# A decoder trunk with token mixers and product-key experts: linear-attention outputs, gathered-row sums and recurrent-unit gates reordered

## The edit

The linear attentions make the increments of chunks 0 to 2 first, in three banks, and then all outputs, in two banks in turns; each chunk's state has its own buffer, the first chunk's outputs use no state, and the last state is no longer made. The scans that stood behind each chunk follow the whole recurrence. VectorE adds the gathered row of a pick six blocks later (`LAG`), and GpSimd starts fetching these rows after the first block's coefficients are ready. The gate matmuls alternate between banks 6, 7 and 2, 3.

```diff
--- before.py
+++ after.py
@@ -54,6 +54,8 @@
 L_E2, L_QS2, L_KS2 = (L_E, L_KD), (L_QS, L_O), (L_KS, 93)
 D_QS2 = (L_QS, 97)
 B_SQ, B_ROOT = 89, 40
+L_STATES = (66, 52, 65)
+S_BANKS, O_BANKS = (2, 3, 5), (4, 2)
 B_Q, B_F, B_V = 89, 93, 97
 D_Q, D_K, D_F, D_V = 75, 79, 83, 85
 
@@ -88,6 +90,7 @@
 NG = 64
 N_GRAN = TD // NG
 VG = 8
+LAG = 6
 
 
 PC = {}
@@ -102,6 +105,7 @@
 SUM_BANK = 6
 LEV_BANKS = ((6, 7), (0, 1))
 TOK_BANKS = (0, 1, 6, 7)
+GATE_BANKS = (6, 2)
 N_IN = 44 + 8
 N_RING = N_IN + 16
 N_STREAM = N_RING + NB
@@ -565,11 +569,12 @@
                 sw = mem(SMALL * T + 768, SMALL * T + 1792).rearrange("p (g m) -> p g m", m=P)
                 for g in range(4):
                     t.take(xc_ready)
-                    if g:
+                    if g >= 2:
                         t.take(cgate_evac)
-                    pe.matmul(ps[:, 6, :], sw[:, g, :], pg(C_X + g), start=True, stop=True)
-                    t.tell(pe.matmul(ps[:, 7, :], sw[:, 4 + g, :], pg(C_X + g), start=True, stop=True), cgate_done)
-                t.take(cgate_evac)
+                    bk = GATE_BANKS[g % 2]
+                    pe.matmul(ps[:, bk, :], sw[:, g, :], pg(C_X + g), start=True, stop=True)
+                    t.tell(pe.matmul(ps[:, bk + 1, :], sw[:, 4 + g, :], pg(C_X + g), start=True, stop=True), cgate_done)
+                t.take(cgate_evac, 2)
 
             def level_systems(b):
                 return [(b, c) for c in range(NC)]
@@ -699,7 +704,7 @@
 
             def linear(qa, ka, va, qs2, beside=None, before=None):
                 qT, kT, QS, KS = pg3(qa, NH), pg3(ka, NH), pg3(L_QS, NH), pg3(L_KS, NH)
-                ATT, KD, S, V = pg3(L_ATT, NH), pg3(L_KD, NH), pg3(L_S, NH, C), pg3(va, NC)
+                ATT, KD, V = pg3(L_ATT, NH), pg3(L_KD, NH), pg3(va, NC)
                 t.take(la_ready)
                 for n in range(8):
                     a, b = (kT, qT) if n == 0 else (pg3(L_KS2[n % 2], NH), pg3(qs2[n % 2], NH))
@@ -720,18 +725,23 @@
                 transposes(KS)
                 if before:
                     before()
-                t.take(s_ready)
+                for c in range(NC - 1):
+                    for h in range(NH):
+                        ins = pe.matmul(ps[:, S_BANKS[c], h * C:(h + 1) * C], KD[:, h, c * C:(c + 1) * C], V[:, c, h * C:(h + 1) * C], start=True, stop=True)
+                    t.tell(ins, s_done)
                 for c in range(NC):
                     q = slice(c * C, (c + 1) * C)
+                    if c:
+                        t.take(s_ready)
+                    if c >= 2:
+                        t.take(o_used)
                     for h in range(NH):
-                        pe.matmul(ps[:, 4, h * C:(h + 1) * C], S[:, h, :], QS[:, h, q], start=True, stop=False)
-                        ins = pe.matmul(ps[:, 4, h * C:(h + 1) * C], V[:, c, h * C:(h + 1) * C], ATT[:, h, q], start=False, stop=True)
+                        at = ps[:, O_BANKS[c % 2], h * C:(h + 1) * C]
+                        if c:
+                            pe.matmul(at, pg3(L_STATES[c - 1], NH, C)[:, h, :], QS[:, h, q], start=True, stop=False)
+                        ins = pe.matmul(at, V[:, c, h * C:(h + 1) * C], ATT[:, h, q], start=c == 0, stop=True)
                     t.tell(ins, o_done)
-                    for h in range(NH):
-                        ins = pe.matmul(ps[:, 5, h * C:(h + 1) * C], KD[:, h, q], V[:, c, h * C:(h + 1) * C], start=True, stop=True)
-                    t.tell(ins, s_done)
-                    t.take(s_ready)
-                    t.take(o_used)
+                t.take(o_used, 2)
 
             def out_projection(l):
 
@@ -987,7 +997,7 @@
                         t.take(vn_done)
                         f(pg(A_VN), ps[:, 3, :], ACT.Copy, vn_ready)
                     t.take(o_done)
-                    f(pg3(o, NH)[:, :, q], ps[:, 4, :].rearrange("p (h t) -> p h t", h=NH), ACT.Copy, o_used)
+                    f(pg3(o, NH)[:, :, q], ps[:, 4 if delta else O_BANKS[c % 2], :].rearrange("p (h t) -> p h t", h=NH), ACT.Copy, o_used)
                     if beside:
                         beside(c)
 
@@ -1047,8 +1057,9 @@
                 a_evacs(0, 4)
                 for g in range(4):
                     t.take(cgate_done)
-                    f(pg(C_R + g), ps[:, 6, :], ACT.Sigmoid, bias=par("b_a", g))
-                    f(pg(C_I + g), ps[:, 7, :], ACT.Sigmoid, cgate_evac, bias=par("b_x", g))
+                    bk = GATE_BANKS[g % 2]
+                    f(pg(C_R + g), ps[:, bk, :], ACT.Sigmoid, bias=par("b_a", g))
+                    f(pg(C_I + g), ps[:, bk + 1, :], ACT.Sigmoid, cgate_evac, bias=par("b_x", g))
                 a_evacs(4, 8)
                 t.take(loga_ready)
                 f(pg(C_A, 4), pg(C_R, 4), ACT.Exp)
@@ -1106,7 +1117,7 @@
                 recurrence(A_V, True, lambda c: silus(YT + 12, c, c + 1))
                 t.take(la_lnin)
                 f(pg(B_F, 4), pg(B_F, 4), ACT.Ln, la_ln)
-                head_norm(A_V, D_Q, between=lambda: ahead(l, 41))
+                head_norm(A_V, D_Q, between=lambda: ahead(l, 42))
                 ahead(l, 43)
 
                 def d_queries(m):
@@ -1333,10 +1344,10 @@
                 for h in range(NH):
                     stt(S[:, h, :], S[:, h, :], col(h, c), ps[:, 5, h * C:(h + 1) * C], mul, add, s_ready if h == NH - 1 else None)
 
-            def linear(q, k, qs2, between=None, beside=None, behind=None):
+            def linear(q, k, qs2, between=None, beside=None):
 
                 tt_mask = ident.unsqueeze(1).broadcast_to([P, NC, C])
-                v(dve.memset(pg(L_S), 0.0), la_ready)
+                v(dve.memset(tmpc, 0.0), la_ready)
 
                 def diff(n):
 
@@ -1377,12 +1388,15 @@
                         beside(n - 1)
                         beside(n)
                 t.take(la_k)
-                v(dve.memset(pg(L_S), 0.0), s_ready)
-                v(dve.tensor_copy(glc.rearrange("p (h c) -> p h c", h=NH), pg3(L_B, NH)[:, :, C - 1::C]))
-                for c in range(NC):
-                    state_update(pg3(L_S, NH, C), lambda h, c: glc[:, h * NC + c:h * NC + c + 1], c)
-                    if behind:
-                        behind(c)
+                for c in range(NC - 1):
+                    t.take(s_done)
+                    new, u = pg3(L_STATES[c], NH, C), ps[:, S_BANKS[c], :]
+                    if c == 0:
+                        v(dve.tensor_copy(pg(L_STATES[0]), u), s_ready)
+                        continue
+                    for h in range(NH):
+                        stt(new[:, h, :], pg3(L_STATES[c - 1], NH, C)[:, h, :], pg3(L_B, NH)[:, h, (c + 1) * C - 1:(c + 1) * C],
+                            u[:, h * C:(h + 1) * C], mul, add, s_ready if h == NH - 1 else None)
 
             def scan_chunks(dst, src, data0):
                 for c in range(NC):
@@ -1515,6 +1529,14 @@
                 tt(coef, dots, weights, mul, coef_ready)
 
             def experts(l):
+                def add_got(p):
+
+                    s = p % len(V_GOT)
+                    dve.wait_ge(got_loaded[s], got_count(l, s, 0, p // len(V_GOT) + 1))
+                    if p:
+                        dve.wait_ge(add_done, l * P + p)
+                    dve.scalar_tensor_tensor(out=pg(Y_GOT, 2), in0=pg(V_GOT[s], 2), scalar=coef[:, p:p + 1], in1=pg(Y_GOT, 2), op0=mul, op1=add).then_inc(add_done, 1)
+
                 v(dve.memset(pg(Y_GOT, 2), 0.0))
                 for b in range(NK):
                     g = b // VG
@@ -1529,11 +1551,10 @@
                     dve.tensor_tensor(hf(v_raw(b), 2), pg(v_raw(b), 2), hf(v_high(b), 2).bitcast(F32), sub).then_inc(v_lo, 1)
                     dve.wait_ge(c_hi, l * NK + b + 1)
                     dve.tensor_tensor(hpart(V_CLO, b % VG), c, hpart(V_CHI, b % VG).bitcast(F32), sub).then_inc(c_lo, 1)
-                    s = b % len(V_GOT)
-                    dve.wait_ge(got_loaded[s], got_count(l, s, 0, b // len(V_GOT) + 1))
-                    if b:
-                        dve.wait_ge(add_done, l * P + b)
-                    dve.scalar_tensor_tensor(out=pg(Y_GOT, 2), in0=pg(V_GOT[s], 2), scalar=coef[:, b:b + 1], in1=pg(Y_GOT, 2), op0=mul, op1=add).then_inc(add_done, 1)
+                    if b >= LAG:
+                        add_got(b - LAG)
+                for p in range(NK - LAG, NK):
+                    add_got(p)
                 for k in range(KC):
                     t.take(yt_done)
                     tt(pg(XT + k), pg(XT + k), ps[:, k % 6, :], add, acc_done)
@@ -1659,7 +1680,9 @@
                     stt(pg(D_F, 2), pg(D_F, 2), 0.0, pg(L_QS, 2), ALU.max, add)
                     ts(pg(D_F, 2), pg(D_F, 2), -1.0 / 16, None, mul)
 
-                linear(B_Q, LB_K, L_QS2, between=d_decay, behind=lambda h: scan_chunks(pg(L_B + h), pg(D_F + h // 2), ones[:, :]))
+                linear(B_Q, LB_K, L_QS2, between=d_decay)
+                for h in range(NH):
```

(3 more changed lines are left out.)

## The computation

```python
def step(state, inp):                        # chunk_gated_linear_attention
    q_i, k_i, v_i, b_i = inp
    o_inter = einsum("bhck,bhkv->bhcv", q_i * exp(b_i), state)
    ...
    o_i = o_inter + einsum("bhij,bhjv->bhiv", attn, v_i)
    b_last = b_i[:, :, -1:, :]
    state = state * exp(b_last[:, :, 0, :, None]) + einsum(
        "bhck,bhcv->bhkv", k_i * exp(b_last - b_i), v_i)
    return state, o_i

def block(xb):                               # peer_ffn, 128 tokens
    ...
    act = gelu(einsum("nd,nhkd->nhk", xb, u[experts]))
    return einsum("nhk,nhkd->nd", gates * act, v[experts])

# rglru_group: the gates of the recurrent unit
r = sigmoid(einsum("btgi,gij->btgj", xblk, w_a) + b_a)
i = sigmoid(einsum("btgi,gij->btgj", xblk, w_x) + b_x)
```

## Where the time went without the edit

| what | value |
| --- | --- |
| median of 3 runs | 4255.82 us (4249.51 to 4261.01) |
| profiled execution: its time, its span | 4251.52 us, 4249.6 us |
| TensorE (matmul) busy | 3915.9 us, 92% |
| TensorE (weight load) busy | 3412.4 us, 80% |
| VectorE busy | 2691.9 us, 63% |
| ScalarE busy | 1810.1 us, 43% |
| GpSimd busy | 2022.0 us, 48% |
| mean granted TensorE clock | 0.956 |
| chain that ended last | TensorE 73%, VectorE 15%, DMA 5%, ScalarE 4%, GpSimd 3% |

### One profiled run, no edit

How to read it: one execution, slowest core, us unless ns; L and a number is a source line. 1 busy time by engine, 2 the same in 40 slices (tenths; PEclk the granted TensorE clock), 3 DMA queues, 4 the chain that set the end, 5 groups by cost and what they waited for, 6 DMA issues and landing times.

```text
span 4249.6 us, 52679 instructions
## 1 busy us (share of the span) xinstructions
PE 3915.9 (92%) x20314; PEld 3412.4 (80%) x20314; DVE 2691.9 (63%) x4398; ACT 1810.1 (43%) x2741; POOL 2022.0 (48%) x1038
## 2 busy tenths in 40 slices
PE   7899868899999999999989988788999999999998
PEld 5578656689989997888866886666999899978886
DVE  4624684238886648878656346822588766488876
ACT  4542443233347653333344434432333576433333
POOL 3333233348875555544323323243588655555551
PEclk9999889999999999999999998899999999999999
DMA  2110101238878899999622101022488788999994
GB/s 102 65 60 11 40 11 65 94 121 261 273 247 317 314 339 372 354 363 348 221 93 70 50 21 35 16 75 94 132 288 275 241 321 308 366 367 349 355 358 160
DMA packets 270936, 844.70 MB, mean 199 GB/s; under 512 B 24896, under 2 KB 90592, under 8 KB 268128
## 3 DMA queue, kind: packets, MB, share of 16 engines
q1 hardware_dynamic: 196960, 572.87, 38.2%
q0 software_dynamic: 73728, 268.47, 17.6%
HBM read 736.39 MB, written 104.86 MB: 198 GB/s over the span
## 4 chain that ended last, share of the span: by engine, by line
PE 73%; DVE 15%; DMA 5%; ACT 4%; POOL 3%; issue 1%; SPq 0%; DVEq 0%; ACTq 0%; POOLq 0%
PE ps L841 24%; PE ps L781 21%; PE ps L509 8%; DVE mid L1267 5%; PE ps L754 4%; PE ps L821 3%; DMA ring<-in_wstream 2%; DVE mid L1358 2%; DVE mid L1273 2%; POOL ring_r L1730 1%; PE ps L650 1%; PE ps L639 1%; DVE back L1267 1%; ACT mid L906 1%; PE ps L647 1%
## 5 line engine op out<-in xcount | busy, mean ns | idle before, releaser
L781 PE MATMUL ps<-ring_r 128*128 128x384 f32 (+1 forms) x3712 | 1001.8, 345 | 18.3 <-POOL ring_r L1730 17.5
L1730 POOL TENSOR_TENSOR ring_r<-ring,ring_r 128x1024 fp32r<-128x1024 f32 x232 | 581.8, 2509 | 427.3 <-ACT ring_r L1172 426.6
L781 PEld LDWEIGHTS ps<-ring_r 128*128 128x128 f32 x3712 | 681.9, 190 | 39.5 <-issue 16.6
L841 PE MATMUL ps<-mid_r,back_r 128*128 128x512 f32 x2880 | 663.2, 391 | 10.3 <-DVE back_r L1531 10.3
L841 PEld LDWEIGHTS ps<-mid_r,back_r 128*128 128x128 f32 x2880 | 543.5, 189 | 124.2 <-DVE mid_r L1529 11.1
L781 PE MATMUL ps<-mid_r,ring_r 128*128 128x384 f32 (+1 forms) x1856 | 635.8, 343 | 0.0
L1702 POOL TENSOR_TENSOR ring_r<-ring,ring_r 128x1024 fp32r<-128x1024 f32 x94 | 249.9, 2661 | 506.0 <-ACT ring_r L916 488.1
L1744 POOL DMA_INDIRECT resid<-in_vexp,back x128 | 238.6, 1864 | 385.4 <-DVE back L1536 382.6
L841 PE MATMUL ps<-ring_r,back_r 128*128 128x512 f32 x1728 | 397.0, 389 | 0.3 <-DVE back_r L1531 0.3
L841 PEld LDWEIGHTS ps<-ring_r,back_r 128*128 128x128 f32 x1728 | 324.3, 188 | 67.9 <-DVE ring_r L1529 0.7
L1183 ACT ACTIVATE back<-ps 128x384 f32<-128x384 f32 x256 | 125.8, 492 | 561.7 <-PE ps L781 553.7
(11 more groups left out here) (245 smaller groups left out, 7109.3 us busy)
## 6 DMA issues: line engine op xcount, KB each, us to landing
ring<-in_wstream SPq DMA_DIRECT2D x326, 512.0 KB, 3.8
mid<-in_vexp SPq DMA_DIRECT2D x160, 512.0 KB, 13.5
back<-in_wstream SPq DMA_DIRECT2D x98, 512.0 KB, 3.7
keys_dram<-back SPq DMA_DIRECT2D x256, 192.0 KB, 5.5
ring<-in_vexp SPq DMA_DIRECT2D x96, 512.0 KB, 9.0
gates_dram<-mid SPq DMA_DIRECT2D x6, 4096.0 KB, 19.8
gates_dram<-back SPq DMA_DIRECT2D x6, 4096.0 KB, 16.0
mid<-keys_dram SPq DMA_DIRECT2D x16, 1536.0 KB, 20.3
```

Source lines behind the costliest of these rows:

```text
L781: ins = pe.matmul(ps[:, n % 2, 0:T - lo_col], w, x_, start=k == 0 and i == 0, stop=k == KC - 1 and i == 2)
L841: ins = pe.matmul(ps[:, 2 + 2 * q + h, :], w, hf(page + h), start=b == 0 and i == 0, stop=b == NK - 1 and i == 2)
L1730: pool.tensor_tensor(hf(u_raw(n), 2), pg(u_raw(n), 2), hf(u_high(n), 2).bitcast(F32), ALU.subtract).then_inc(u_lo, 1)
```

## On the chip

The kernel now needs 1.4% less time.

The changed kernel takes 4187.62 us (median of 4 runs, 4186.16 to 4196.87) against 4252.66 us for the kernel before beside it (4243.19 to 4261.01). The ratio is 0.9855, 95% interval 0.9839 to 0.9870. The medians are 65.0 us apart; the ratio, which is not that of the medians, gives 62 us, with 55 to 68 us by its interval.

What follows compares the result with a forecast made beforehand. TensorE was taken to bound the kernel, standing idle for other engines where the change acts. Attentions 28 us, gates 10 and experts 4 sum to 42 us: 4256 - 42 = 4214 us, range 4198 to 4232 us.

Steps and rivals of the forecast that it cites:

- the values: Expert values: adds six blocks later hold gathers back, leaving key loads more DMA; 2 us a layer, 4 in all.
- the gates: Recurrent unit's gates: with two bank pairs the last pair and its sigmoids end near 117.6; 5 us a layer, 10 in all.
- the attentions: Both linear attentions of each layer: increments first, updates beneath outputs; 8 and 6 us, 28 us over two layers.
- the last convolution: At the gates: it ended at 114.03, yet the next projection started only at 122.90 before the change.
- about 10 us: Linear attention: three increments (3.2 us), then outputs of 0.9 and three times 1.8 us, updates beneath, instead of 18.4 us.
- about 12 us after the start: First attention, VectorE: a copy, two 1.50 us updates and four 1.80 us scans end then instead of 20; 8 us won.
- the 8 counted: First linear attention: VectorE carries on alone and ends about 12 us after the start instead of 20; 8 us won.
- the 6 counted: Second linear attention: output projection also needs GpSimd's split of the first mixers' outputs, less early; 6 us won.
- The six trailing adds: End of the experts: six adds of 1.28 us are hidden, as VectorE is over 18 us early there.
- The strongest way to a slower kernel: Ring and gathers give back the 42 us, trailing adds (7.7 us a layer) precede final sums: 4271 us; slower 0.02.

## Looking back

### Why the prediction was wrong: right way, 23 us too few

The forecast was faster, by 42 us, to 4214 us with a range of 4198 to 4232; measured were 4187.6 us, 65.0 us less than before (ratio 0.9855, interval 0.9839 to 0.9870). The gain is TensorE's waits that went, in four places: in the two traces 24.9 us in the linear attentions, 14.6 us at the expert values, 12.7 us at a value projection, 12.6 us at the recurrent unit's gates. The forecast had nothing for the value projection, 4 us for the values, 10 for the gates and 28 for the attentions; so the 23.4 us that the traces have beyond its 42 are 12.7 of a term left out, 10.6 and 2.6 of terms too small, less 3.1 of one too large, and 0.6 elsewhere. The prediction failed in two steps, one left out and one term mis-sized; a third, smaller one follows them.

**The step that was left out.** The sum had terms for attentions, gates and values only. The diff also raises one number: ScalarE splits ring blocks up to 42, not 41, before it waits for TensorE's head sums. Before, TensorE waited 4.29 us for block 42, and the 48 matmuls behind the wait took 13.87 us; after, they start without a wait and take 11.22 us. That is 6.9 us in layer 0; over the stage the traces show 6.1 and 6.6 us. With this number alone put into the kernel before, the time fell by 9.7 us (ratio 0.9976, interval 0.9964 to 0.9988); with it alone taken out of the changed kernel, TensorE's waits for split ring blocks there went from 9.8 to 18.3 us and the stage took 6.3 and 6.4 us more, while the time rose by 7.7 us by the medians, though its ratio to the kernel before is that of the changed kernel, 0.9855, so that the times of that run alone do not show it. The row for it was in the list of waits before, 18.3 us at line 559 (of which 8.5 went), larger than the gates' 12.5 us.

**The term that was mis-sized.** "Adds six blocks later hold the next gathers back and leave these loads more of the DMA engines; I count 2 us a layer" had the mechanism right and the size wrong: 7.2 and 7.4 us. With the later adds alone taken back the kernel took 4209.2 us, 21.6 us more, 16.0 us of it in the expert values. With the adds still in their own turn and only gathers 8 to 15 held until the second group of keys had landed it took 4193.6 us, so the traffic of the gathers is the cause. Two things were missed in the count. From the first matmul of the values to the use of the second group of keys the gathers moved 6.57 MB before and 2.72 MB after; at about 400 GB/s the difference of 3.85 MB is about 9.6 us, and the keys were used 24.5 us after that matmul instead of 34.2 us, so TensorE's gap went whole. I had counted none of it in bytes. And a gap costs more than itself. Windows of the kernel before, around the gap (us, busy time of each engine, then granted clock, DMA share, GB/s):

```profile
1600.00:1617.00 17.00, 17.00 (x76) 13.87 (x74) 9.78 (x12) 3.48 (x5) 8.78 (x4) 1.00 1.04 392
1617.00:1623.00 6.00, 0.31 (x2) 0.20 (x2) 2.57 (x4) 2.42 (x3) 0.00 (x0) 0.95 1.02 407
1623.00:1630.00 7.00, 7.00 (x25) 5.65 (x26) 7.00 (x9) 2.94 (x4) 2.02 (x2) 0.80 1.04 401
```

TensorE is idle for 5.7 us, and then the granted clock is 0.80 over 7 us: part of them at the lower of its two levels, 1.2 GHz, not 2.4. The 54 matmuls from 1622.83 on take 13.93 us, where the next 54 take 12.40. Gap and slow matmuls are 5.7 + 1.5 = 7.2 us, just what the stage gained. In layer 1 the gap before was 4.58 us and the 54 matmuls behind it took 15.31 us: 4.6 + 2.9 = 7.5 us, against 7.4 gained.

**The gates: a row read for the wrong thing.** I took the last convolution, ending at 114.03, for the input of the last gate pair, and so expected the next projection at 117.6. The changed kernel's timeline, one line of VectorE, two of TensorE and one of ScalarE, shows that it is not:

```profile
111.44 2.33 DVE L1284 SCALAR_TENSOR_TENSOR mid<-mid,pc 128x512 f32<-128x512 f32 x3
...
112.31 1.02 PE L575 MATMUL ps<-mid,back 128*128 128x512 f32 x2
...
115.75 11.18 PE L513 MATMUL ps<-resid_r,ring_r 128*128 128x512 f32 x48 [1.56 <-ACT back L916]
...
115.01 0.69 ACT L916 ACTIVATE back<-ps,pc 128x512 f32<-128x512 f32 x1
```

The last pair starts at 112.31, while that convolution, one of the delta rule's, runs until 113.77. What ends the stretch is the last of ScalarE's eight sigmoids, at 115.70; they start at 108.97 and follow each other every 0.72 us, but for 1.1 us of waiting for TensorE. So the stage gained 7.1 and 5.5 us instead of 5 each. With the gates alone the kernel gained 10.1 us, 11.5 us by the ratio.

**What held.** The linear attentions were counted at 28 us; alone they brought 29.3 us (ratio 0.9921, interval 0.9903 to 0.9939), and 24.9 us in the trace of all. The recurrence was to take "about 10 us" of TensorE and ScalarE, and the scans to end "about 12 us after the start". In the changed kernel's timeline of the first attention, against the 4.60 us a chunk of before:

```profile
552.64 2.94 PE L730 MATMUL ps<-back,mid 128*128 128x128 f32 x24 [1.32 <-ACT mid L916]
...
553.94 0.69 DVE L1395 COPY mid<-ps 128x512 f32<-128x512 f32 x1 [4.64 <-PE ps L730]
...
554.80 3.03 DVE L1284 SCALAR_TENSOR_TENSOR mid<-mid,ps 128x128 f32<-128x128 f32 x8 [0.17 <-PE ps L730]
...
557.87 7.30 DVE L1404 TENSOR_TENSOR_SCAN mid<-ones,back 128x128 f32<-128x128 f32 x16
```

The increments take 2.94 us, the two updates run beneath TensorE's outputs, ScalarE's last copy ends at 562.54, 9.9 us after the start, and the scans end at 565.17, after 12.5 us. Up to TensorE's next work it is 10.7 us instead of 18.4, 7.7 us of the 8 counted. In the second attention of that layer it is 13.2 us instead of 18.4, 5.2 us of the 6 counted: its increments take 4.29 us, not 2.94. The six trailing adds cost nothing, as forecast: TensorE waits as long ahead of its final transposes as before, 3.23 us, and that for ScalarE. The strongest way to a slower kernel, ring and gathers giving the gain back, did not come: nothing is lost between the stages but 1.6 us in layer 0, and layer 1 has 2.2 us more.

### What to carry to other kernels

Go through a diff number by number and ask of each what waits for it, before adding up the terms that its title names; then hold the list against the bounding engine's list of waits, where a wait larger than one already priced is a missing term. Where the DMA engines are full, price a held-back transfer by the bytes that it no longer moves ahead of the awaited load, over the rate of that stretch, and add to a TensorE gap what the matmuls behind it take longer. Before a row is taken as the end of a stage, see which tile it writes and who reads it.

### What the runs showed of the hardware

- With the DMA engines full, gathers from GpSimd's queue and plain loads took about half of the traffic each (49.7% and 53.1% of the engines' time); a 1.5 MB load issued among them took 28.3 us to land, and 17.4 us when the gathers held 27.8%. With the adds in their own turn it was 28.6 us at 54.5%, and with gathers held back as well 19.0 us at 28.1%.
- A TensorE gap of 5.7 us was followed by a stretch at a granted clock of 0.80, with 54 matmuls in 13.93 us instead of 12.40; in layer 1 they took 15.31 us after a gap of 4.58 us, and after the 5.94 us gap of the kernel with the adds in their own turn they took 14.64 us.
